# Three norms of a two-block transformer kernel at other places in the order of work

**Trace summary.** How to read it: one execution, slowest core, us unless ns; L and a number is a source line. 1 busy time by engine, 2 the same in 40 slices (tenths; PEclk the granted TensorE clock), 3 DMA queues, 4 the chain that set the end, 5 groups by cost and what they waited for, 6 DMA issues and landing times.

```text
span 2856.2 us, 26891 instructions
## 1 busy us (share of the span) xinstructions
PE 2056.2 (72%) x9570; PEld 1438.5 (50%) x9570; DVE 1378.4 (48%) x3142; ACT 417.0 (15%) x1058; POOL 1103.9 (39%) x1089
## 2 busy tenths in 40 slices
PE   8899899999889859786989999888520013323555
PEld 6788688876558648664767754446300000000111
DVE  3210256013327998966664345114479977564100
ACT  2311221012422122112000113311100000000000
POOL 1000011000003445545554543432565557777665
PEclk9899989989779969988999989989755556555677
DMA  6254359434227969988999987876787789999998
GB/s 232 74 155 141 103 208 347 152 96 133 71 89 290 348 229 342 348 318 323 362 406 349 384 310 288 292 279 225 285 327 281 289 303 363 363 364 370 384 361 329
DMA packets 214727, 779.13 MB, mean 273 GB/s; under 512 B 23892, under 2 KB 26516, under 8 KB 213572
## 3 DMA queue, kind: packets, MB, share of 16 engines
q0 software_dynamic: 155136, 564.97, 52.6%
q1 hardware_dynamic: 57272, 207.44, 20.6%
q10 hardware_dynamic: 2187, 5.01, 0.5%
HBM read 770.75 MB, written 6.58 MB: 272 GB/s over the span
## 4 chain that ended last, share of the span: by engine, by line
PE 52%; issue 15%; POOL 15%; DVE 11%; DMA 4%; ACT 2%; another core or an unknown queue 1%; ACTq 0%; DVEq 0%; POOLq 0%; SPq 0%
PE bank L546 39%; POOL main L489 15%; PE bank L710 4%; PE bank L649 2%; PE bank L665 2%; DMA main<-in_peer_v,idxT 2%; PE bank L614 2%; DMA main<-in_peer_u,idx 1%; DVE main L1405 1%; PE bank L656 1%; DVE small L1362 1%; PE bank L622 1%; DVE dots L1405 1%; DVE small L1359 1%
## 5 line engine op out<-in xcount | busy, mean ns | idle before, releaser
L546 PE MATMUL bank<-main,ring 128*128 128x256 f32 x4864 | 1085.3, 385 | 40.3 <-DVE main L1558 16.4
L546 PEld LDWEIGHTS bank<-main,ring 128*128 128x128 f32 x4864 | 932.6, 193 | 199.8 <-issue 45.1
L489 POOL DMA_INDIRECT main<-in_peer_v,idxT x512 | 527.6, 1031 | 499.0 <-PE bank L710 312.2
L489 POOL DMA_INDIRECT main<-in_peer_u,idx x512 | 539.8, 1054 | 465.3 <-DVE dots L1405 192.7
L710 PE MATMUL bank<-main,score_a 128*32 128x512 f32 x2048 | 358.8, 816 | 407.6 <-DMA main<-in_peer_v,idxT 377.0
L710 PEld LDWEIGHTS bank<-main,score_a 128*32 128x32 f32 x2048 | 73.7, 133 | 655.5 <-issue 654.3
L1405 DVE CUSTOM_DVE_ANT_0 main<-main 128x1024 f32<-128x1024 f32 x256 | 313.7, 1225 | 186.1 <-DMA main<-in_peer_u,idx 171.7
L1405 DVE CUSTOM_DVE_ANT_0 main<-main,h_a 128x1024 f32<-128x1024 f32 x256 | 313.6, 1225 | 97.2 <-DMA main<-in_peer_u,idx 69.3
L969 ACT ACTIVATE main<-bank 128x256 f32<-128x256 f32 (+4 forms) x346 | 146.6, 439 | 870.6 <-PE bank L546 708.1
L546 PE MATMUL bank<-ring,main 128*128 128x512 f32 (+3 forms) x624 | 239.4, 543 | 1.8 <-DMA ring<-in_w_stream 1.1
L482 POOL DMA_DIRECT2D main<-in_w_ada x48 | 25.5, 536 | 447.2 <-DVE main L1578 447.2
(11 more groups left out here) (221 smaller groups left out, 1363.5 us busy)
## 6 DMA issues: line engine op xcount, KB each, us to landing
ring<-in_w_stream SPq DMA_DIRECT2D x370, 512.0 KB
main<-in_w_ada POOLq DMA_DIRECT2D x48, 512.0 KB, 7.4
main<-in_peer_u,idx POOLq DMA_INDIRECT x512
main<-in_peer_v,idxT POOLq DMA_INDIRECT x512
main<-in_sub_keys SPq DMA_DIRECT2D x2, 1024.0 KB, 9.3
main<-rows_d SPq DMA_DIRECT2D x1, 1536.0 KB
main<-in_xT ACTq DMA_DIRECT2D x1, 1024.0 KB, 5.0
main<-in_memT POOLq DMA_DIRECT2D x1, 1024.0 KB, 8.8
```

The costliest lines, as they stand in the source:

```text
L489: gp.indirect_dma_start(rows_buf[:, slot, :], None, table, bass.IndirectOffsetOnAxis(ap=where, axis=0)).then_inc(landed[slot], 16)
L546: ins = pe.matmul(o, lhsT, rhs, **kw)
```

**Old kernel.**

- time before, median of 3 runs: 2858.24 us (2852.95 to 2862.33)
- the profiled execution, its time and its span: 2858.05 us, 2856.2 us
- TensorE (PE) busy: 2056.2 us, 72%
- VectorE (DVE) busy: 1378.4 us, 48%
- ScalarE (ACT) busy: 417.0 us, 15%
- GpSimd (POOL) busy: 1103.9 us, 39%
- chain that ended last: PE 52%, issue 15%, POOL 15%, DVE 11%
- memory traffic over the span: 272 GB/s

**Computes.**

```python
def rmsnorm(x, g):
    xf = x.astype(jnp.float32)
    y = xf * lax.rsqrt(jnp.mean(xf * xf, axis=-1, keepdims=True) + EPS)
    return (y * g.astype(jnp.float32)).astype(x.dtype)
...
        h = rmsnorm(x, g_norm[l, 0])
        q, k, v, su, sv, pc, gate = split_columns(h @ w_in[l])
...
        mem_n = rmsnorm(mem, g_mem[l])
        ym = memory_attention(hm, mem_n, w_q_mem[l], w_kv_mem[l], w_o_mem[l])
...
    mod = jax.nn.silu(c.astype(jnp.float32)) @ w_ada.astype(jnp.float32) + b_ada.astype(jnp.float32)
    shift1, scale1, gate1 = mod[:, 0], mod[:, 1], mod[:, 2]
...
        h = _modulate(x, norm1_g, shift1, scale1)
...
        x = x + gate1 * (o @ w_o)
        h2 = _modulate(x, norm2_g, shift2, scale2)
        x = x + gate2 * _peer(h2, w_pq, sub_keys, peer_u, peer_v)
```

**Change tried.** The memory's sums come behind the first linear stage (sgu), and its spread in the middle of the next eight chunks. The second half's first norm is made in the first half: its squares between the two parts of the output projection (o2), its sums ahead of the turning of h2, its spread and scaling behind it, with tiles of its own for the squares and the roots; the load of the second half's x is issued ahead of weights that it followed before. At norm 3 the sums of the second block's first norm come ahead of the eight mod rows, and its spread in the middle of them. The modelled clock loses the 8 us that the second half's first norm had. In the diff the plan of results (OUTS), whose entries move alike, is left out.

```diff
-ONCE = ("ss_mem", "kv_mem_k", "kv_mem_v", "mod")
+ONCE = ("ss0", "ss_mem", "kv_mem_k", "kv_mem_v", "mod_cols", "mod_rows", "ss_next")
...
+        sq_next = region(F0 + 2048, KB, W)
...
-        std, rstd = sm(TH), sm(TH)
+        std, rstd, std_next, rstd_next = sm(TH), sm(TH), sm(TH), sm(TH)
...
                 sp.dma_start(sub_keys, T["sub_keys"]).then_inc(S["sub_in"], 16)
-                weights(hf, o2 + RING - 1, pq)
                 if hf == 0:
                     sp.wait_ge(S["lin_evacuated"], LIN[0]["o2"])
                     sp.dma_start(xT, T["xT"][1]).then_inc(S["x_in"], 16)
+                weights(hf, o2 + RING - 1, pq)
                 weights(hf, pq, pq + RING)
...
-            def sums(nb, first=0):
+            def sums(nb, first=0, sq=sqT):
 
                 b = bank()
                 for k in range(nb):
                     sq_seen[0] += 1
                     pe.wait_ge(S["sq_ready"], sq_seen[0])
                     for t in range(TH):
-                        last = mm(b[:, t:t + 1], sqT[:, first + k, t * P:(t + 1) * P], ones[:, 0:1],
+                        last = mm(b[:, t:t + 1], sq[:, first + k, t * P:(t + 1) * P], ones[:, 0:1],
                                   start=k == 0 and t == 0, stop=k == nb - 1, skip_group_check=True)
                 results(last)
...
                 if hf == 0:
                     pe.wait_ge(S["consts_in"], 16)
                     pe.wait_ge(S["ones_ready"], 2)
-                norm()
-                if hf == 0:
                     norm()
                 mark("sgu")
                 linear_tok(hT, 4, 512, first_wait=h_block)
-                linear_fm(hT, 8)
+                if hf == 0:
+                    sums(KB)
+                linear_fm(hT, 4)
+                if hf == 0:
+                    spread()
+                linear_fm(hT, 4)
                 mark("qkv")
                 linear_tok(hT, 1, P)
                 linear_fm(hT, 5)
@@ -825,11 +829,16 @@
...
                     results(last)
+                    sums(KB)
                     for s in range(2, 6):
+                        if s == 4:
+                            spread()
                         for half in range(2):
                             b = bank()
                             results(mm(b[:, :], ones[:, :], mod[:, s, half * 512:(half + 1) * 512], start=True, stop=True))
-                norm()
+                    tick(8.0)
+                else:
+                    norm()
                 mark("cq")
                 linear_fm(hT, 5, first_wait=h_block)
...
                 mark("h2")
+                if hf == 0:
+                    sums(KB, sq=sq_next)
                 tick(6.0)
...
                 tick(6.0)
+                if hf == 0:
+                    spread()
                 mark("pq")
...
-                ac.wait_ge(S["x_in"], 16 * (hf + 1))
-                squares(lambda k: xT[:, k, :], KB)
-                if hf == 0:
+                    ac.wait_ge(S["x_in"], 16)
+                    squares(lambda k: xT[:, k, :], KB)
                     ac.wait_ge(S["ones_ready"], 2)
-                norm_std(D)
-                if hf == 0:
-                    ac.wait_ge(S["mem_in"], 16)
-                    squares(lambda k: memT[:, k, :], KB)
                     norm_std(D)
                     ac.wait_ge(S["cols_in"], 16)
                     ac.activation(silu_c, cols[:, COLS["c"]], ACT.Sigmoid).then_inc(S["sig_c"], 1)
                 until(hf, "sgu")
                 for t in range(TH):
                     evac(vS[:, t, :], ACT.Gelu_apprx_tanh)
-                if hf:
+                if hf == 0:
+                    ac.wait_ge(S["mem_in"], 16)
+                    squares(lambda k: memT[:, k, :], KB)
+                    norm_std(D)
+                else:
                     ac.wait_ge(S["x2_saved"], 16)
                 for j in range(4):
                     evac(cT[:, j, POOL_PAD:], width=W)
...
+                ac.wait_ge(S["diag_ready"], norms[0])
                 ac.activation(std, rstd, ACT.Sqrt, scale=1.0 / 512, bias=eps[:, 0:1]).then_inc(S["vstd_ready"], 1)
...
                 norm_std(D)
                 if hf == 0:
                     evac(mod_cols, width=2 * KB)
+                residual_squares(2)
+                norm_std(D)
+                if hf == 0:
                     for s in range(2, 6):
                         for half in range(2):
                             evac((gate2[:, half * 512:(half + 1) * 512] if s == 5 else mod[:, s, half * 512:(half + 1) * 512]))
-                residual_squares(2)
-                norm_std(D)
...
                     until(hf, "o2", 0.2 + 0.4 * half)
                     for t in range(TH):
                         evac(o2_tok[:, t, half * 512:(half + 1) * 512])
+                    if hf == 0 and half == 0:
+                        ac.wait_ge(S["kv_saved"], 32)
+                        ac.wait_ge(S["x_in"], 32)
+                        squares(lambda k: xT[:, k, :], KB, sq=sq_next)
                 for t in range(TH):
                     g = TH * hf + t
                     ac.wait_ge(S["x2_ready"], 2 * TH * hf + TH + t + 1)
                     ac.activation(o2_tok[:, t, :], x_tok[:, t, :], ACT.Square, accum_out=std[:, t:t + 1]).then_inc(S["h2_sq"], 1)
                     ac.wait_ge(S["h2_sq"], g + 1)
                     ac.activation(rstd[:, t:t + 1], std[:, t:t + 1], ACT.Sqrt, scale=1.0 / D, bias=eps[:, 0:1]).then_inc(S["h2_std"], 1)
+                if hf == 0:
+                    norm_std(D, std_next)
                 for t in range(TH):
                     for half in range(2):
                         evac(h2T[:, half * 4:half * 4 + 4, t * P:(t + 1) * P], src=lambda b: b[:, :].rearrange("p (a b) -> p a b", a=4))
-                if hf == 0:
-                    ac.wait_ge(S["kv_saved"], 32)
...
-            def spread(sums_out):
+            def spread(sums_out, std=std, rstd=rstd):
...
-                ve.wait_ge(S["x_in"], 16 * (hf + 1))
-                spread(lin["ss0"])
-                scale_blocks(hT, xT, cols[:, COLS["g0"]], KB, S["h_ready"])
-                if hf == 0:
-                    spread(lin["ss_mem"])
-                    scale_blocks(memT, memT, cols[:, COLS["g_mem"]], KB, S["mem_ready"])
+                    ve.wait_ge(S["x_in"], 16)
+                    spread(lin["ss0"])
+                    scale_blocks(hT, xT, cols[:, COLS["g0"]], KB, S["h_ready"])
                     ve.wait_ge(S["sig_c"], 1)
                     st(ve.tensor_tensor(silu_c, silu_c, cols[:, COLS["c"]], ALU.mult), S["silu_ready"])
                     st(ve.memset(cT[:, :, 0:POOL_PAD], 0.0))
...
                 until(hf, "sgu", 0.4)
+                if hf == 0:
+                    spread(lin["ss_mem"])
+                    scale_blocks(memT, memT, cols[:, COLS["g_mem"]], KB, S["mem_ready"])
                 for t in range(TH):
...
                 if hf == 0:
-                    evacuated(lin["mod"] + 1)
+                    evacuated(lin["mod_cols"] + 1)
                     st(ve.scalar_tensor_tensor(mod_cols[:, KB:], mod_cols[:, KB:], 1.0, cols[:, COLS["norm1_g"]], ALU.add, ALU.mult))
                 spread(lin["ss6"])
...
                 if hf == 0:
+                    ve.wait_ge(S["x_in"], 32)
+                    spread(lin["ss_next"], std_next, rstd_next)
+                    scale_blocks(hT, xT, cols[:, COLS["g0"]], KB, S["h_ready"])
                     experts_now.until(pace.at(0, "end"))
...
```

More of the change, by code:

```diff
@@ L100 @@
          [c for c in range(N_CHUNKS) if not FIRST_CHUNK["kv_mem_k"] <= c < FIRST_CHUNK["q_mem"]]]
-OUTS = (("ss0", 1), ("ss_mem", 1), ("sgu_v", 2), ("pool_c", 4), ("sgu_u", 4), ("v_attn", 2), ("q_attn", 4), ("k_attn", 1), ("sp", 4), ("pooled", 4),
+OUTS = (("ss0", 1), ("sgu_v", 2), ("ss_mem", 1), ("pool_c", 4), ("sgu_u", 4), ("v_attn", 2), ("q_attn", 4), ("k_attn", 1), ("sp", 4), ("pooled", 4),
         ("gate0", 8), ("branch0", 8), ("gate1", 8), ("branch1", 8), ("gate2", 8), ("branch2", 8), ("out", 8), ("ss1", 1),
-        ("kv_mem_k", 4), ("ss2", 1), ("kv_mem_v", 2), ("q_mem", 4), ("o_mem", 8), ("ss3", 2), ("up", 32), ("down", 8), ("ss5", 1), ("mod", 9), ("ss6", 1),
+        ("kv_mem_k", 4), ("ss2", 1), ("kv_mem_v", 2), ("q_mem", 4), ("o_mem", 8), ("ss3", 2), ("up", 32), ("down", 8), ("ss5", 1), ("mod_cols", 1), ("ss6", 1), ("mod_rows", 8),
         ("cq", 5), ("misc", 2), ("ss_latent", 2), ("fox_v", 2), ("uq", 4), ("ukv", 4), ("fox_q", 2), ("fox_k", 2), ("fcum", 1),
-        ("kT", 4), ("qT", 4), ("fkT", 4), ("fqT", 4), ("x_tok", 4), ("o2", 4), ("h2T", 4), ("pq", 32))
-ONCE = ("ss_mem", "kv_mem_k", "kv_mem_v", "mod")
+        ("kT", 4), ("qT", 4), ("fkT", 4), ("fqT", 4), ("x_tok", 4), ("o2", 4), ("ss_next", 1), ("h2T", 4), ("pq", 32))
+ONCE = ("ss0", "ss_mem", "kv_mem_k", "kv_mem_v", "mod_cols", "mod_rows", "ss_next")
 LIN = [{}, {}]
@@ L969, in evac, with squares @@
                 ac.activation(dst, s, func, **kw).then_inc(S["lin_evacuated"], 1)
```

(6 more changed lines are left out.)

**After the run.** The kernel needs nearly the same time, 0.24% less.

The change took 2852.97 us as the median of 20 runs (2847.31 to 2861.87) beside 2860.30 us of the kernel before (20 runs, 2852.55 to 2869.71): a ratio of 0.9976, 95% interval 0.9965 to 0.9986. That is 7 us faster, between 4 and 10; forecast were 12 us and 2846 us. The profiled execution took 2847.41 us and is thus one of the fastest; its span of 2845.6 us stands beside 2856.2 us, so that the two traces differ by more than the medians.

What follows compares the result with a forecast made beforehand. TensorE was taken to bound the first half where the change acts, VectorE from the seam to the second half's band attention, expert rows in between; 3 - 1 + 10 = 12 us gave 2846 us, between 2836 and 2855.

Steps and rivals of the forecast that it cites:

- norm 3: Second block's first norm, first half: with sums first, the wait for squares, root and spread fall behind the products; 3 us saved.
- the start: Memory's norm: sums only moved; one 1 us wait goes, a new one for ScalarE costs about 2 us; minus 1 us.
- the seam: Between the halves: second half's sums, 10.89 us wait and spread go, 17 us of TensorE; 10 us reach the end.
- VectorE loses 5 us of its own work and three or four dots: Up to the band attention: spread and eight scalings go, some 5 us, and three or four expert dots, some 4 us.
- the rest comes back as a longer wait: At the second half's band attention: what TensorE saves beyond 10 us returns as a longer wait, 15.18 us before.
- from there the saving should last: From the band attention to the end: the 10 us stay saved, as the last gathers wait for the second half's routing.

**Why the forecast was too large.**

The forecast was 12 us: 3 for norm 3 (the second block's first norm, with its sums put ahead of the eight products that spread the modulation's rows), minus 1 at the start (the memory's norm), and 10 for the seam between the two halves (the second half's first norm, made in the first half). Measured were 7 us (4 to 10). The direction held, but the seam's term and its being kept to the end did not, and the 7 us are not won where the forecast had them, so that the right direction doesn't speak for the argument.

**The main cause.** The seam took TensorE 17.5 us, and VectorE decides whether they count. It works through the first half's experts (a dot product per gathered row, and the routing that picks the rows) between the steps of the second half. More than half of the seam's time was VectorE's to begin with: 10.89 us of it were a wait for VectorE, which did 14 of those dots, from 917.35 us on, ahead of its step in the norm at 935.41 us. The forecast had taken all of it for TensorE's own time. In the kernel before with the dots 54 us later in the modelled clock the wait was 1.11 us, and the seam took 7.7 us. With the norm gone the dots are still there, and TensorE waits for them at the second half's first attention, the band attention. The output projection, some 290 us behind the seam, then waits for VectorE's merges of the gated branches, by 14.92 us before and by 15.50 us after. It starts 291.8 us after the last key scores before the change and 292.2 us after it. When 17.33 us of idle products were put on TensorE in place of the seam, it started after 287.9 us, and the kernel took 0.9949 of the time before, no more than the change's 0.9976. TensorE's time at the seam was free. When the expert dots of the changed kernel were set 24 us later in the modelled clock, VectorE had 232.3 us to do up to the projection instead of 258.4 us, the projection started after 263.3 us, and the kernel took 2821.68 us where the kernel before took 2871.57 us. The Trainium skill, "Perfetto Trace Analysis", section Optimization Strategies, says that where the matmul engine idles for others, the engines that block the critical path are the ones to improve. By that rule what VectorE has ahead of it was the thing to shorten, and these runs agree: 0.9949 with TensorE's time put back, 0.9817 with VectorE's dots moved.

**At the band attention the seam's 10 us came out as 7.6 us.** Said was that VectorE loses 5 us of its own work and three or four dots, and that the rest comes back as a longer wait. The trace has 51 dots ahead of the band attention instead of 55 and 10.5 us less of VectorE's work between the key scores and there (80.1 instead of 90.6 us), while 2.9 us more of idle came in. The first of the attention's row minima, which TensorE waits for, came 89.9 us after the last key scores instead of 97.5 us, so 7.6 us were won, and TensorE's wait grew from 15.18 to 22.81 us.

**The step that failed is "from there the saving should last".** Of the 7.6 us at the band attention 5.3 us were left at the start of the gates and nothing at the output projection, 292.2 us behind the last key scores instead of 291.8 us. The step was argued from the end of the kernel, where the last gathers wait for the second half's routing, and not from the next place where TensorE waits for VectorE. In the stretch behind the start of the gates TensorE is busy throughout, so that 4.5 us less of work on VectorE bring nothing. And with 8 us taken from the modelled clock, the routing of 128 tokens for one head, 10.5 us on VectorE, slipped behind two merges, with 7.5 us of it in the stretch ahead of the output projection: that stretch took 62.4 us instead of 56.7 us. With the 8 us put back, this routing stood where it had been, but the band attention waited 29.58 us, and the projection started after 291.2 us. Both ways the gain was gone by then. As part of the sum, the seam's 10 us measured 5.6 us when the seam was changed alone (ratio 0.9981, 0.9965 to 0.9997).

**Norm 3 was said to bring 3 us and the start to cost 1 us.** Together the two brought 0.9 us when they were made alone (2861.18 us beside 2862.03 us, ratio 0.9997, 0.9984 to 1.0010). At the start the new wait was 1.48 us, but the sums, now behind a linear stage, ran in 3.95 us instead of 6.83 us, and the first 70 us came out even; in five other kernels with this order the same sums took 3.73 to 6.46 us, at granted clocks of 1.00 to 0.55. Up to norm 3 the trace then loses 3.2 us, the first 2.2 us of it from the first half's band attention to the first gate (92 to 130 us), where the work is the same but the granted clock was 0.69 instead of 0.78. At norm 3 the waits fell as forecast, and the sums paid for it: ahead of the mod rows they ran at the low one of TensorE's two levels, 1.2 instead of 2.4 GHz, in 6.96 us instead of 3.70 us (granted clock 0.50 instead of 1.00). The stretch lasted 24.7 us instead of 23.8 us at a granted clock of 0.59 instead of 0.72, and the work behind it more than won the time back at 0.96 instead of 0.92. So norm 3 did shorten the first half: from the sums of the feed-forward's norm to the last key scores it took 308.1 us before, 303.0 us with the whole change and 301.3 us with the first half's two parts alone. But the output projection of the second half started only 0.7 us earlier with those two parts than in the kernel before, at 1211.66 us instead of 1212.36 us, though the last key scores ended 2.9 us earlier. The Trainium skill, "TensorE: Matmul & The Clock Gate", section What's actually happening, says that the clock follows how busy the array has recently been. The trace agrees in so far as the sums at the low level follow TensorE's waits in the norm before, and 6.81 us of products of one column whose granted clock was 0.50 as well.

**Not settled** is where the 7 us that were measured are won. Most of them seem to belong to the seam's part, which took 0.9981 (0.9965 to 0.9997) of the time before when it was made alone. But at the start of the down projection the two traces stand within 0.3 us of each other (1496.39 and 1496.13 us). What the profiled execution is ahead by at its end, 10.6 us, it gained after that, for the most part between the second block's first linear stage and pq: 302.2 us before (1647.80 to 1949.96), 294.7 us after (1644.93 to 1939.63). This stretch took 302.8 us in the kernel with the seam's part alone and 310.9 us in the one with the idle products, so it differs by more than the 7 us among kernels in which TensorE does the same work there, and its cause stays open.

**What to carry to other kernels.**

Idle time removed from one engine counts only as far as the next place where that engine waits for another one. Look first at what the other engine did during the idle time, as work that must still be done comes back as a wait further on. Follow each such place to the end before the saving is added up, and test it by putting the time back as idle work. Where a second stream of work is laid between the steps of a first by a clock modelled at build time, a change of that clock moves whole packages across the places where the first stream waits, and that can be worth more than the change itself. Here a start of the second stream 24 us later was worth 43 us, and the same change 7 us or, with the stream 54 us later in both kernels, 47 us.

**What the runs showed of the hardware.**

32 products of one column each, of one shape, took 3.70 us behind the products of the modulation's rows, at a granted clock of 1.00, and 6.96 us ahead of them, at 0.50, in every kernel with either order: moving a short step to where its inputs are ready can move it to where the granted clock is low. The same 32 products behind the first linear stage took 3.7 to 4.0 us in three kernels and 6.3 to 6.5 us in three others, with the same work ahead of them, at granted clocks of 0.92 to 1.00 and of 0.55 to 0.56: one trace is not enough to price such a step.

Weights that TensorE asks for sooner can come late: behind the removed seam it waited 1.48 to 2.53 us for the weight stream in three kernels, and VectorE idled 6.1 to 8.2 us ahead of its dots up to the band attention, beside 1.8 to 4.7 us in three kernels where the weights were asked for later. With the dots and their gathers 24 us later both were all but gone (no such wait, and 1.0 us). That weights and gathered rows hinder each other fits this, but no run took it apart.
